# A two-layer trunk with top-2 experts: the layout of the expert weight loads, and how the first modulation is summed

**Trace summary.** The page is one execution under the profiler, slowest core; times in us unless marked ns, Lnnn a source line. Parts: engine busy times, 40 slices in busy tenths (PEclk is TensorE's granted clock), DMA queues, the critical chain, the costliest instruction groups (busy, mean ns, idle before and its releaser), DMA issues.

```text
span 2397.8 us, 30172 instructions
## 1 busy us (share of the span) xinstructions
PE 2059.3 (86%) x9424; PEld 1647.0 (69%) x9424; DVE 1737.5 (72%) x1589; ACT 1271.1 (53%) x1200; POOL 128.3 (5%) x194
## 2 busy tenths in 40 slices
PE   1889999996799999999983987767689999999992
PEld 0758786865688777787772774645578877788871
DVE  5858686867588888888886435545678887888883
ACT  1231313133577777777773325354367777777771
POOL 2000000001100000000002000000100000000001
PEclk9999999996899999999996988888699999999996
DMA  9646575752899999999995120102399999999993
GB/s 324 215 166 241 188 260 180 265 170 80 320 374 394 381 367 385 368 374 390 367 350 186 59 74 18 62 17 72 133 333 385 366 383 367 371 391 388 379 360 143
DMA packets 199340, 638.23 MB, mean 266 GB/s; under 512 B 12880, under 2 KB 21136, under 8 KB 199296
## 3 DMA queue, kind: packets, MB, share of 16 engines
q1 hardware_dynamic: 178816, 569.94, 64.1%
q0 software_dynamic: 20480, 67.75, 7.8%
HBM read 591.97 MB, written 45.67 MB: 266 GB/s over the span
## 4 chain that ended last, share of the span: by engine, by line
DMA 30%; PE 30%; DVE 20%; issue 9%; ACT 8%; POOL 1%; DVEq 1%; SPq 0%; ACTq 0%; POOLq 0%
DMA w_raw<-in_moe_w 26%; DVE w_lo L255 10%; PE acc L260 7%; PE acc L261 7%; PE acc L262 7%; ACT w_hi L248 6%; DVE scratch L373 3%; PE aux L1445 2%; PE aux L260 1%; DMA w_raw<-in_ret_w_in 1%; PE aux L262 1%; PE aux L261 1%; PE acc L805 1%; ACT w_raw L1343 1%; DVE small L1706 1%
## 5 line engine op out<-in xcount | busy, mean ns | idle before, releaser
L255 DVE TENSOR_TENSOR w_lo<-w_raw,w_hi 128x2048 fp32r<-128x2048 f32 x468 | 1066.5, 2289 | 269.4 <-ACT w_hi L248 254.5
L248 ACT ACTIVATE w_hi<-w_raw 128x2048 fp32r<-128x2048 f32 x468 | 895.2, 1916 | 534.7 <-DMA w_raw<-in_moe_w 297.2
L260 PE MATMUL acc<-w_hi,act_hi 128*128 128x512 f32 (+1 forms) x2016 | 781.6, 388 | 67.6 <-DVE w_lo L255 47.7
L262 PE MATMUL acc<-w_hi,act_lo 128*128 128x512 f32 (+1 forms) x2016 | 765.9, 380 | 0.0
L261 PE MATMUL acc<-w_lo,act_hi 128*128 128x512 f32 (+1 forms) x2016 | 765.8, 380 | 0.0
L260 PEld LDWEIGHTS acc<-w_hi,act_hi 128*128 128x128 f32 x2016 | 385.3, 191 | 172.8 <-DVE w_lo L255 65.8
L262 PEld LDWEIGHTS acc<-w_hi,act_lo 128*128 128x128 f32 x2016 | 384.6, 191 | 71.9
L261 PEld LDWEIGHTS acc<-w_lo,act_hi 128*128 128x128 f32 x2016 | 386.0, 191 | 65.9
L260 PE MATMUL aux<-w_hi,act_hi 128*128 128x512 f32 x560 | 223.1, 398 | 10.7 <-DVE act_lo L662 10.6
L261 PE MATMUL aux<-w_lo,act_hi 128*128 128x512 f32 x560 | 219.9, 393 | 0.0
L262 PE MATMUL aux<-w_hi,act_lo 128*128 128x512 f32 x560 | 219.9, 393 | 0.0
(11 more groups left out here) (221 smaller groups left out, 1541.5 us busy)
## 6 DMA issues: line engine op xcount, KB each, us to landing
w_raw<-in_moe_w SPq DMA_DIRECT2D x420, 1024.0 KB, 6.8
w_raw<-in_ada_w SPq DMA_DIRECT2D x48, 1024.0 KB, 5.6
w_raw<-in_ret_w_in SPq DMA_DIRECT2D x24, 1024.0 KB, 5.3
scratch<-x_rows SPq DMA_DIRECT2D x35, 512.0 KB, 8.2
y_rows<-scratch POOLq DMA_DIRECT2D x35, 512.0 KB, 8.1
x_rows<-pick POOLq DMA_DIRECT2D x4, 3072.0 KB, 15.8
w_raw<-in_kv_ada_w SPq DMA_DIRECT2D x8, 1024.0 KB, 8.9
w_raw<-in_ret_w_out SPq DMA_DIRECT2D x8, 1024.0 KB, 5.1
```

Of the source, the lines that this page charges most:

```text
L248: eng.activation(WH[:, wslot, :], RAW[:, rslot, :], ACT.Copy).then_inc(hi_done, 1)
L255: eng.tensor_tensor(WL[:, wslot, :], RAW[:, rslot, :], WH[:, wslot, :].bitcast(F32), ALU.subtract).then_inc(raw_used, 1)
L260: nc.tensor.matmul(out_ap, ah, wh, start=first, stop=False)
L262: return nc.tensor.matmul(out_ap, al, wh, start=False, stop=last)
```

**Timings so far.**

- median of 3 runs: 2398.15 us (2389.81 to 2407.28)
- profiled execution, its own time: 2399.39 us
- span of the profile: 2397.8 us
- busy: PE, PEld, DVE, ACT, POOL: 86%, 69%, 72%, 53%, 5%
- DMA: 638.23 MB in 199340 packets, mean 266 GB/s
- chain that ended last: DMA 30%, PE 30%, DVE 20%, issue 9%, ACT 8%

**Computes.**

```python
c_act = silu(c)
for layer in range(2):
    sh1, sc1, g1, sh2, sc2, g2 = split(c_act @ ada_w[layer] + ada_b[layer], 6)
    h = rmsnorm(x, norm_mix[layer]) * (1 + sc1) + sh1
    y = retention(h) if layer == 0 else diff_attention(h, k_shared, v_shared)
    x = x + g1 * y
    h = rmsnorm(x, norm_ffn[layer]) * (1 + sc2) + sh2
    x = x + g2 * experts(h)          # top-1 group, top-2 experts inside it

def experts(t):                      # tokens sorted by expert, padded to blocks of 128
    for block, e in blocks:
        xi = t[tokens_of(block)]
        hid = silu(xi @ w1[e]) * (xi @ w3[e])
        y[block] = hid @ w2[e]       # w1, w3, w2: (1024, 1024) float32 per expert
```

**Modification.**

1. A chunk of expert weights puts rows 2p and 2p+1 in partition p, one run of 8 KB in DRAM. To match, the transposes of `XR` and `HID` take every second column of a stretch of 256, so that piece k holds the columns of the same parity.
2. Of each of the first four half rows, VectorE sums the first chunk alone, four pieces; TensorE multiplies the second chunk by `c`, broadcast over the columns of the stationary matrix, and adds VectorE's sum with a matrix of ones, in one PSUM bank for each half row. The result stands on all 128 partitions. VectorE adds a bias that was loaded broadcast and writes into the norm's tiles; nothing goes through DRAM.
3. The slots of the start are released to the next start chunks one by one, and to the heads' chunks all eight together, after the fourth half row.

```diff
-        ROWS0 = SC[0:1, 8448:8448 + 4 * 512]
+        BIAS0 = sc(8448, 2048)
...
             pool.dma_start(v["G"], NORM_GAIN[n].broadcast_to([P, D])).then_inc(mod_in, 16)
             if n == 0:
-                hold(pool, row_out, 64)
+                return
...
             if t == 0:
-                dve.wait_ge(mod_in, 48 * (n + 1))
+                dve.wait_ge(mod_in, 48 * n + 16)
...
+        def first_ada_dve(dve, o, q):
+
+            slot = 2 * q % RING
+            dve.wait_ge(raw_arrived[slot], 16 * (2 * q // RING + 1))
+            if q >= 2:
+                dve.wait_ge(ada_ps, q - 1)
+            for k in range(4):
+                w, s = RAW[:, slot, k * 512:(k + 1) * 512], cT[:, k:k + 1]
+                if k == 0:
+                    o.step(dve.tensor_scalar(ACC1[q % 2], w, s, None, ALU.mult))
+                else:
+                    o.step(dve.scalar_tensor_tensor(ACC1[q % 2], w, s, ACC1[q % 2], ALU.mult, ALU.add))
+            dve.sem_inc(pre_dve, 1)
+            dve.sem_inc(ada_ready, 1)
+
+        def first_ada_pe(pe, q):
+
+            slot = (2 * q + 1) % RING
+            pe.wait_ge(raw_arrived[slot], 16 * ((2 * q + 1) // RING + 1))
+            for k in range(4):
+                last = nc.tensor.matmul(AUX[:, q, :], cT[:, 4 + k:5 + k].to_broadcast([P, P]), RAW[:, slot, k * 512:(k + 1) * 512],
+                                        start=(k == 0), stop=False)
+            last.then_inc(pre_pe, 1)
+            pe.wait_ge(ada_ready, q + 1)
+            nc.tensor.matmul(AUX[:, q, :], ONES[:, 0:1].to_broadcast([P, P]), ACC1[q % 2], start=False, stop=True).then_inc(ada_ps, 1)
+
+        def first_ada_row(dve, o, q):
+
+            v = norm_views(0)
+            half = v["B" if q < 2 else "S"][:, (q % 2) * 512:(q % 2 + 1) * 512]
+            dve.wait_ge(ada_ps, q + 1)
+            if q == 0:
+                dve.wait_ge(bias_in, 64)
+            o.step(dve.tensor_tensor(half, AUX[:, q, :], BIAS0[:, q * 512:(q + 1) * 512], ALU.add))
+            dve.sem_inc(row_ready, 1)
...
         def expert_chunk(sp, layer, what, q, expert, used):
 
             src = io[W_OF[what]][layer:layer + 1, ds(expert, 1), q * 256:(q + 1) * 256, :]
-            load_chunk(sp, q, src.rearrange("o e (k p) n -> p (o e k) n", p=P), 2, used)
+            load_chunk(sp, q, src.rearrange("o e (p k) n -> p (o e k) n", k=2), 2, used)
...
+        def by_pair(rows):
+
+            return rows.rearrange("q (m p k) -> q m k p", p=P, k=2)
...
-                last = nc.tensor.transpose(AUX[:, 2 + k // 4, (k % 4) * P:(k % 4 + 1) * P], XR[:, k * P:(k + 1) * P], ident)
+                last = nc.tensor.transpose(AUX[:, 2 + k // 4, (k % 4) * P:(k % 4 + 1) * P], by_pair(XR)[:, k // 2, k % 2, :], ident)
...
-                last = nc.tensor.transpose(AUX[:, 2 + k // 4, (k % 4) * P:(k % 4 + 1) * P], HID[:, k * P:(k + 1) * P], ident)
+                last = nc.tensor.transpose(AUX[:, 2 + k // 4, (k % 4) * P:(k % 4 + 1) * P], by_pair(HID)[:, k // 2, k % 2, :], ident)
...
             for m in range(PRE_CHUNKS):
                 q = m // 2
-                load_chunk(sp, m % RING, k_rows(io["ada_w"][0:1, :, q * 512:(q + 1) * 512], 4, m % 2), 4, m + 1)
+                if m >= RING:
+                    sp.wait_ge(pre_pe if m % 2 else pre_dve, m // 2 - 1)
+                load_chunk(sp, m % RING, k_rows(io["ada_w"][0:1, :, q * 512:(q + 1) * 512], 4, m % 2), 4, None)
...
-            for q in range(4):
-                pool.dma_start(ROWS0[:, q * 512:(q + 1) * 512], io["ada_b"][0:1, q * 512:(q + 1) * 512]).then_inc(bias_in, 16)
-            for q in range(4):
-                hold(pool, row_ready, q + 1)
-                pool.dma_start(ada_rows[q:q + 1, :], ROWS0[:, q * 512:(q + 1) * 512]).then_inc(row_out, 16)
             norm_pool(pool, 0)
+            pool.dma_start(BIAS0, io["ada_b"][0:1, 0:2048].broadcast_to([P, 2048])).then_inc(bias_in, 64)
+            hold(pool, row_ready, 4)
...
             pe.wait_ge(table_in, 16)
+            pe.wait_ge(cact_done, 1)
             for q in range(4):
-                ada_sum(pe, q, q % 2)
+                first_ada_pe(pe, q)
+            pe.wait_ge(row_ready, 4)
...
             for q in range(4):
-                ada_acc(dve, o, q, q % 2, [(2 * q) % RING, (2 * q + 1) % RING], [(2 * q) // RING + 1, (2 * q + 1) // RING + 1])
+                first_ada_dve(dve, o, q)
                 if q:
-                    ada_row(dve, q - 1)
-            ada_row(dve, 3)
+                    first_ada_row(dve, o, q - 1)
+            first_ada_row(dve, o, 3)
+            dve.sem_inc(raw_used, PRE_CHUNKS)
```

More of the change, by code:

```diff
@@ L153, in build_trunk @@
         cact_done, ada_ready, ada_ps = sem("cact_done"), sem("ada_ready"), sem("ada_ps")
+        pre_dve, pre_pe = sem("pre_dve"), sem("pre_pe")
         row_ready, row_out = sem("row_ready"), sem("row_out")
@@ L368, in ada_acc @@
                     if m == 0 and k == 0:
-                        if not isinstance(q, int) or q >= 2:
-                            dve.wait_ge(ada_ps, q + (-1))
+                        dve.wait_ge(ada_ps, q + (-1))
                         o.step(dve.tensor_scalar(ACC1[buf], w, s, None, ALU.mult))
@@ L382, in ada_row @@
         def ada_row(dve, q):
-            first = isinstance(q, int)
-            bias = ROWS0[:, q * 512:(q + 1) * 512] if first else ROW
             dve.wait_ge(ada_ps, q + 1)
-            dve.wait_ge(bias_in, 64 if first else (q + 1) * 16)
-            dve.tensor_tensor(bias, AUX[0:1, 3, :], bias, ALU.add).then_inc(row_ready, 1)
+            dve.wait_ge(bias_in, (q + 1) * 16)
+            dve.tensor_tensor(ROW, AUX[0:1, 3, :], ROW, ALU.add).then_inc(row_ready, 1)
+        def first_ada_dve(dve, o, q):
[28 more added lines that the diff above has]
+            dve.sem_inc(row_ready, 1)
         def ada_store(pool, q, bias, flat):
-            hold(pool, row_out, q * 16)
             pool.dma_start(ROW, bias).then_inc(bias_in, 16)
@@ L393, in ada_store @@
             pool.dma_start(ada_rows[flat, :], ROW).then_inc(row_out, 16)
+            hold(pool, row_out, q * 16 + (-48))
         def head_half(h, j):
@@ L1200, in _ @@
                         with pool.If(h < 1):
-                            hold(pool, row_out, 96)
+                            hold(pool, row_out, 32)
                             pool.dma_start(GATE, rows2[2:3, :].broadcast_to([P, D])).then_inc(gate_in, 16)
@@ L1222, in moe @@
                 return N
-            hold(pool, row_out, 16 * HALVES)
+            hold(pool, row_out, 16 * (HALVES - 4))
             hold(pool, y_store, 16 * RH)
```

**Predicted.** The prediction took the expert stages as bound by weight transfers, with TensorE close behind. From 2398 us it took 32 us for the expert blocks and 12 us for the start, giving 2354 us, range 2324 to 2391.

**Effect.** Slower: a run takes 1.2% more time than it did.

The kernel after took 2426.06 us (median of 7 runs, 2415.98 to 2430.25), the kernel before beside it 2393.60 us: a ratio of 1.0124, 95% interval 1.009 to 1.0158. It is slower; 2354 us was forecast. The profiled execution took 2416.84 us, with a span of 2415.3 us, 17.5 us more than the span before.

A forecast was written before the change was run, and what follows sets the result against it.

The forecast's parts named there:

- a packet's cost as a fixed part and a part by size: Expert weight loads: 13 ns a packet whatever its size, so 8 KB costs 335 ns in place of 348, 3.8% less.
- a gain of 32 us: Expert stages: 35.2 us a block, 0.9 us less, over 35 blocks.
- TensorE's strided weight loads stay hidden: Transposes in the expert blocks: their weight loads, 140 ns now, stay hidden if they grow a little.
- strongest rival: Expert blocks: strided weight loads double, 2.2 us a block, or large packets gain nothing; 2415 us; no own chance, slower 0.04.
- The start, 12 us: Kernel start: TensorE takes half of VectorE's work, ends near 38 us, and the first norm starts some 12 us earlier.
- nothing later gives this back: After the first norm: the 12 us stay won, as head weights released together still land within the norm's 18 us.

**Why the prediction was wrong.**

**The main cause.** The change was to speed up the expert stages, which are bound by their weight transfers, through packets of 8 KB. They moved 371 GB/s in place of 378 (690 to 1230 us), and that is the loss: the expert loads and their transposes alone took 2414.7 us against 2394.4, ratio 1.0095 (1.0068 to 1.0122). Kernels with the old loads moved 376 to 381 GB/s in this window. A block moves twelve chunks of 1.05 MB and two halves of that, 13.6 MB: 36.1 us at 378 GB/s and 36.7 us at 371, an estimated 24 us over 35 blocks, beside the 20 us measured. The whole change took 2426.1 us against 2393.6, 32 us more; its interval (1.009 to 1.0158) overlaps that of the expert part, and no run accounts for the 12 us between them. In layer 1 its profile shows 367 GB/s, and that of the expert part alone 374. What the larger packet brought with it is the new placement: neighbouring partitions read 8 KB apart in DRAM, not 4 KB. With packets left at 4 KB, two transfers a chunk and only the rows moved, the ratio went from 1.0039 (1.0012 to 1.0066) to 1.0169 (1.013 to 1.0208), of which the strided transposes are an estimated 0.002; with 16 KB apart and one transfer a chunk it was 1.0484 (1.043 to 1.0539). So placement takes time at an unchanged packet size. That it is also what made the 8 KB packets slower than forecast fits the share of slow packets (over 1.5 times the median), 6.0% with them and 6.3% with 4 KB packets at the same distance, against 3.9% before, but it is argued, since no run has 8 KB packets at the old distance.

The Trainium skill, "DMA: Bandwidth & Descriptors", section "Latency and other measured facts", reports for copies between HBM tensors that they slow down when the row pitch of the partitions is a large power of two, in a list that begins at 512 KiB, and offers channel aliasing of the partitions' streams as an inference. The runs here show a smaller loss in that direction already at pitches of 8 and 16 KB; they don't show its mechanism.

**The step that failed first: a packet's cost as a fixed part and a part by size, the same for any layout.** The forecast drew a line through the mean time of 4 KB packets (174 ns) and of 1.8 KB packets (84 ns), got 13 ns a packet, and took 3.8% off each chunk and, with some jitter added, 0.9 us off each block. The fixed part is there: undisturbed, 8 KB take 309 ns in place of 318, 9 ns less. But the mean is 341.3 ns in place of 345.6, only 1.2% less, since 6.0% of the packets were slow in place of 3.9%. And the engines did not stay busy: fewer than 16 packets, one for each engine, were under way in 22% of the time in place of 13%, so that the rate fell although the mean cost per byte had not risen. A chunk landed 7.2 us after its issue in place of 6.8. The forecast had a gain of 32 us here, and the experiment of these loads alone shows a loss of 20 us.

**That TensorE's strided weight loads stay hidden: right, nearly.** They grew from 140 to 206 ns, eight transposes from 1.03 to 1.11 us, 0.16 us a block. With these alone the kernel ran one block fewer; with that block added (36.1 us, an estimate) it is 2398.6 us against 2394.4, 0.2%, and in layer 0, where the blocks are the same, 594.8 us against 593.6. The doubling that the forecast named in its strongest rival (2415 us) did not come. The other half of that rival, that large packets travel no better, is what came: 2426 us, where slower had a chance of 0.04.

**The start, 12 us: wrong in size, and no gain clear of noise is left in the time.** The norm began at 44.75 us in place of 51.5, 6.8 us earlier. Not the sums but the chunks held it back: the first quarter's four multiplications took 6.50 us and the second's 3.60, against a forecast of 9.3 us with the closing sum and half of that. The second chunk, on which TensorE begins, was there at 14.96 us, not at about 9, and the last one at 37.34 us: its load was issued at 25.8 us, when TensorE was done with the second quarter's chunk, and then stood in the queue behind the load of `x`. Then came what the forecast had ruled out with "nothing later gives this back". The head's chunks, released all together, were issued behind the last sum; the second weight chunk, issued at 47.05 us, took 28.0 us to land, while the zero fills of `x_rows` and `y_rows` were under way, where in the kernel before it was issued at 36.2 us and took 8.1 us. That the zero fills made it late was not tried by itself. ScalarE waited 10.68 us for it, and of the 6.8 us 1.7 were left at its low part. With the start alone the first y rows came at 678.0 us in place of 678.2, and the kernel took 2393.3 us against 2394.4, ratio 0.9991 (0.997 to 1.0011).

**What stays open.** At 16 KB apart 8 KB packets did far better than 4 KB ones (1.0131 against 1.0484), so size helps at the same distance there; at 8 KB apart the two sizes differ by less than their intervals once the second transfer a chunk (0.4%) is taken off. A run of 8 KB at the old distance of 4 KB can't exist, so the two can't be parted for the change itself. The distance is not all that moved: in the 4 KB kernels 8 and 16 KB apart a transfer also skips the rows in between, which the change does not. Which part of an address makes packets slow, and how the runs are shared out over the engines, was not found. That slow packets are what leaves engines without work is argued from the two rising together; and whether a ring of more than four slots would hide it was not tried, though SyncE waited for a slot 405 of the 540 us before the change and 414 after. A last kernel with the same runs of 8 KB handed to other partitions fell to 270 GB/s, with 71% of its packets over 1.5 times the 309 ns of the others; it may be another mechanism.

**What to carry to other kernels.**

In a stage bound by transfers, a new layout changes two things, the packet and the distance of the rows that neighbouring partitions read, and the second can outweigh the first: 2.8% saved on an undisturbed packet became a rate 2% lower. Compare the rate of a steady window, the spread of single packets and the time with engines idle, not only a mean, before pricing a packet. And when loads are released later and together, look at what else is issued in that moment: a chunk that takes 28.0 us in place of 8.1 gives back an early start.

**What the runs showed of the hardware.**

- The rate of loads of 1 MB from DRAM fell as the rows of neighbouring partitions moved apart: for 4 KB packets 378, 367 (377 with as many transfers at the old distance) and 343 GB/s at 4, 8 and 16 KB; for 8 KB packets 371 and 367 GB/s at 8 and 16 KB.
- A packet takes 159 ns for 4 KB and 309 ns for 8 KB if nothing disturbs it. In seven kernels 3.6 to 7.9% took over 1.5 times that, most of all where the rate was lowest.
- A DMA share of 1.00 in the profile doesn't mean 16 busy engines: with 4 KB packets 8 KB apart fewer than 16 packets were under way in 21% of the time at a share of 1.00.
- The weight load of a transpose of 128x128 float32 takes 140 ns from neighbouring columns, 206 ns from every second and 207 ns from every fourth; the pace of eight in a row changes only from 1.03 to 1.11 us. The Trainium skill, "SBUF — State Buffer", section "Door 1: The DMA port swizzle", says that a stride of up to four float32 values is free, within a 16-byte line; the weight loads here don't agree, each by itself, though nearly all of it is hidden in the sequence.
